# One decoder layer on eight cores: three products in column halves, the padding mask on VectorE, a narrower last product

## The chip, the cores and the metric

The kernel runs on the 8 cores of one Trainium2 chip. Each core computes the 64 tokens whose number is congruent to its own number modulo 8. The cores exchange nothing: what all of them need (keys and values) each computes for itself, and each reads the whole weight stream from HBM. The metric is the device time of the slowest core in microseconds; lower is better.

## The reference

One layer of a decoder trunk with 512 tokens and 1024 channels, all in float32. Cut to what the change touches:

```python
u = rms_norm(h, norm_mix)
...
y_a = o_a @ w_out_a            # dilated window attention, 4 head slots
y_b = o_b @ w_out_b            # gated linear attention
y_c = o_c @ w_out_c            # sparse attention: indexer, top 128 keys, 12 heads
g_a, g_b, g_c = split(sigmoid(u @ w_gate + b_gate), 3)
h = h + (g_a * y_a + g_b * y_b + g_c * y_c) @ w_o
f = rms_norm(h, norm_ffn)
h = h + (silu(f @ w_ffn_gate) * (f @ w_ffn_up)) @ w_ffn_down
e = rms_norm(h, norm_ple)
h = h + sigmoid(e @ w_ple_gate) * (p_i @ w_ple_proj)
```

Scores of the window attention are masked where a key lies before the start of the sequence.

## The kernel before

**Layout.** A core's own 64 tokens by 1024 channels are kept as 128 partitions by 512 columns: partition 0 to 63 holds channels 0 to 511, partition 64 to 127 the same tokens' channels 512 to 1023. `own_part` (line 1103) makes one block of a product `tokens @ weights` in that form: for each chunk of 128 input channels two matmuls with 64-column stationary operands (the tokens, turned), the one into partitions 0 to 63 and the other into 64 to 127 of a PSUM bank, each over up to 512 weight columns. The trace shows each float32 matmul as two records. A product's result is turned back by transposes (`turn`, line 1141), so that the next product can use it as stationary operand.

**Weights.** `weight_blocks` cuts all weights into blocks of at most 1 MB. They lie in HBM as one stream in the order of use. SyncE's program loads block after block into 9 ring buffers and 8 pages (places that earlier stages have left); each load waits until the former user of its place is done. The whole stream is some 95 MB for each core.

**Order.** Nothing is planned at run time. Each engine has its program written out by hand and meets the others at semaphores: `full_at(name)` says that TensorE has filled the bank of `name`, `free_of(name)` that its reader is done. Banks rotate: PROJ (three banks) over the products, TURN (two) over the transposes, SCORE (three) over the rest.

**The places of the change.**
- Window scores: `sa` and `sb` (lines 1281 to 1288). After each score product a small matmul (lines 1282 and 1287) adds the padding mask with an identity matrix. VectorE then adds the bias tables `table_a` and takes the row minimum in one custom operation (line 910). The tables come by DMA from GpSimd's queue. VectorE otherwise works there on the top-k rounds (lines 849 and 850).
- Sparse attention: for each pair p of heads TensorE makes the scores `sc{p}`, VectorE adds the table (line 910), ScalarE takes the exponential (line 655), VectorE normalises (lines 985 and 986), TensorE turns the result (`sparse_turn`), and ScalarE copies it out (line 650). `sc_` has two buffers, so VectorE waits for the turn of p-2 before it writes the scores of p. At p = 3 VectorE also takes up the linear attention's result (lines 1010 to 1017).
- Merge: `yc` is TensorE's last branch product (24 records). VectorE multiplies it by its gate and adds it to `merged` in two halves (lines 1048 and 1051), TensorE turns `merged` (line 1430), ScalarE copies it to `mT` (line 669), and the product `wo` starts.
- Residual sums: `wo` is added to `x_own` (line 1062), turned, multiplied by the norm's gain into `fT` (line 1058), and `fg0` starts. The same happens after `down` (lines 1077 and 1058) ahead of `pg0`. Beside this ScalarE squares h, and TensorE joins the two half sums (line 1437).
- End: `pg0` and `pg1`, 256 columns each. ScalarE takes the sigmoid (line 695), VectorE multiplies by `ple` and adds h (lines 1085 and 1086), and SyncE stores.

## Time and profile before

| | |
|---|---|
| median of 2 runs | 350.82 us (350.71 to 350.93) |
| the profiled execution | 352.66 us, its span 350.9 us |
| spans of cores 0 to 3 | 315.2, 318.8, 344.8, 345.5 us |
| spans of cores 4 to 7 | 350.6, 350.9, 348.2, 350.3 us |
| TensorE matmul busy, core 5 | 331.0 us, 94% |
| VectorE, ScalarE, GpSimd busy | 105.3, 80.4, 17.3 us |
| HBM read | 99.53 MB, 285 GB/s over the span |

The trace is of core 5, the slowest; other cores are named where they are meant. The span runs from the first to the last instruction; the execution's own time has 1.8 us around it. A busy TensorE isn't TensorE at full speed: the granted clock is given as a share of 2.4 GHz, and matmul durations follow it. Times of a row are microseconds from the span's start.

### The profile page before, as it was taken

To read this page: it belongs to the slowest core of one execution; us is meant where nothing else is said; L and a number is where in the kernel's file an instruction comes from. 1 tells how busy PE (TensorE), PEld (TensorE's weight loads), DVE (VectorE), ACT (ScalarE), POOL (GpSimd) and SP (SyncE) were. 2 spreads that over 40 slices of the span, in tenths; PEclk is the share of its full clock that TensorE was granted. 3 is DMA by queue.
4 is the path that set the end of the run, shared out by engine and by line. 5 is a ranking of instruction groups with operands and counts; after the bars stand their busy time and mean duration, and the time that the engine had idled before them with its cause. 6 is when DMAs were issued, how large, how long until landed. Compare 5 with 4: busy or idle time off the path is not lost.

```text
span 350.9 us, 3554 instructions; the slowest of 8 cores (315.2 to 350.9 us)
## 1 busy us (share of the span) xinstructions
PE 331.0 (94%) x1417; PEld 150.8 (43%) x1417; DVE 105.3 (30%) x242; ACT 80.4 (23%) x137; POOL 17.3 (5%) x32
## 2 busy tenths in 40 slices
PE   8899939999999999999999999899898999999985
PEld 4795312423334334565695444435223323433343
DVE  1530201295175041890364113471301010100011
ACT  4702021832030102400204153344002001110021
POOL 1030000002400000000403000000000000000000
PEclk9999977888888888888888888889989988888888
DMA  7999999999999899628899987979999999999970
GB/s 191 338 323 331 328 338 323 355 283 306 256 244 301 243 302 311 229 106 233 199 319 306 324 279 239 293 247 284 311 347 334 335 345 350 339 344 347 300 246 30
DMA packets 17047, 100.51 MB, mean 286 GB/s; under 512 B 2696, under 2 KB 3208, under 8 KB 6664
## 3 DMA queue, kind: packets, MB, share of 16 engines
q1 hardware_dynamic: 14256, 95.59, 83.9%
q0 software_dynamic: 1024, 2.30, 3.7%
q10 hardware_dynamic: 1752, 2.41, 2.3%
q8 instruction: 11, 0.18, 0.2%
q14 instruction: 4, 0.03, 0.0%
HBM read 99.53 MB, written 0.40 MB: 285 GB/s over the span
## 4 chain that ended last, share of the span: by engine, by line
PE 93%; DVE 3%; issue 2%; ACT 1%; POOL 0%; DVEq 0%; POOLq 0%
PE bank L1110 46%; PE bank L1127 14%; PE bank L1137 5%; PE bank L1145 4%; PE bank L1164 4%; PE bank L1349 3%; PE bank L1302 3%; PE bank L1368 2%; PE bank L1151 2%; PE bank L1225 2%; PE bank L1268 1%; PE bank L1393 1%; ACT gl L542 1%; PE bank L1326 1%; PE bank L1281 1%
## 5 line engine op out<-in xcount | busy, mean ns | idle before, releaser
L1110 PE MATMUL bank<-ring,uo 128*64 128x512 f32 x192 | 52.8, 699 | 0.0
L1127 PE MATMUL bank<-u,ring 128*128 128x512 f32 x96 | 50.2, 684 | 0.0
L1127 PEld LDWEIGHTS bank<-u,ring 128*128 128x128 f32 x96 | 20.3, 216 | 28.7 <-issue 28.7
L1110 PEld LDWEIGHTS bank<-ring,uo 128*64 128x64 f32 x192 | 14.4, 155 | 33.0 <-issue 32.8
L1110 PE MATMUL bank<-ring,fT 128*64 128x512 f32 (+1 forms) x112 | 26.2, 616 | 0.3 <-DVE fT L1058 0.3
L1110 PE MATMUL bank<-page,fT 128*64 128x512 f32 (+1 forms) x80 | 20.4, 653 | 0.0
L1137 PE MATMUL bank<-ring,u 128*128 128x256 f32 (+1 forms) x48 | 17.2, 524 | 0.0
L1072 DVE SCALAR_TENSOR_TENSOR hid<-bank,st,silu_g 128x512 f32<-128x512 f32 (+1 forms) x3 | 2.1, 706 | 44.1 <-PE bank L1110 44.1
L1110 PEld LDWEIGHTS bank<-ring,fT 128*64 128x64 f32 x112 | 8.5, 150 | 15.7 <-issue 15.3
L1164 PE MATMUL bank<-u,ring 128*128 128x128 f32 (+1 forms) x128 | 14.7, 274 | 0.6 <-DVE st L742 0.6
L1164 PEld LDWEIGHTS bank<-u,ring 128*128 128x128 f32 (+1 forms) x128 | 14.3, 174 | 0.8 <-issue 0.8
L1137 PEld LDWEIGHTS bank<-ring,u 128*128 128x128 f32 x48 | 10.7, 223 | 6.6 <-issue 5.4
L1110 PE MATMUL bank<-page,hidT 128*64 128x512 f32 x48 | 13.4, 701 | 0.0
L524 ACT COPY bk<-bank 128x512 f32<-128x512 f32 x4 | 2.3, 587 | 41.1 <-PE bank L1127 41.1
L1110 PEld LDWEIGHTS bank<-page,fT 128*64 128x64 f32 x80 | 6.3, 155 | 12.3 <-issue 12.3
L1302 PE MATMUL bank<-ring,u 128*128 128x256 f32 x32 | 11.5, 470 | 0.0
L1110 PE MATMUL bank<-ring,hidT 128*64 128x512 f32 x40 | 11.4, 699 | 0.0
L849 DVE MAX8 st<-score 128x8 f32<-128x512 f32 x16 | 11.1, 691 | 0.3
L850 DVE MATCH_REPLACE8 score<-st,score 128x512 f32<-128x512 f32 x16 | 10.8, 675 | 0.0
L1349 PE MATMUL bank<-xn,attz 128*64 128x512 f32 x40 | 10.7, 701 | 0.0
L684 ACT COPY hidT<-bank 128x512 f32<-128x512 f32 (+1 forms) x3 | 1.7, 551 | 38.5 <-PE bank L1145 38.5
L459 POOL DMA_DIRECT2D table_c<-scratch x12 | 6.2, 536 | 77.9 <-PE bank L1268 77.9
(251 smaller groups left out, 379.7 us busy)
## 6 DMA issues: line engine op xcount, KB each, us to landing
ring<-w_stream SPq DMA_DIRECT2D x56, 1024.0 KB, 11.9
page<-w_stream SPq DMA_DIRECT2D x25, 1024.0 KB, 12.7
ring<-w_stream SPq DMA_DIRECT2D x6, 768.0 KB, 14.5
page<-w_stream SPq DMA_DIRECT2D x3, 768.0 KB, 15.7
x_tok<-x SPq DMA_DIRECT2D x4, 512.0 KB, 9.5
table_c<-scratch POOLq DMA_DIRECT2D x12, 128.0 KB, 5.1
ring<-w_stream SPq DMA_DIRECT2D x1, 864.0 KB, 7.4
gate<-b_gate ACTq DMA_DIRECT2D x6, 128.0 KB, 13.6
```

Of the source, the lines that this page charges most:

```text
L849: for ins in (lambda: dve.max(top8, score[:, :]), lambda: dve.match_replace(score[:, :], top8, score[:, :], TAKEN)):
L850: lambda: dve.match_replace(score[:, :], top8, score[:, :], TAKEN)):
L1110: last = pe.matmul(dst[OWN * a:OWN * a + OWN, 0:w], lhs(k), view[:, kk, w * a:w * a + w], start=(k == 0), stop=(k == kc - 1))
L1127: last = pe.matmul(dst[0:m, :], block_view(n)[:, k, c0:c0 + m], u[:, k, :], start=(k == 0), stop=(k == KD - 1))
L1137: last = pe.matmul(dst, lhs(k), block_view(n)[:, kk, 0:w], start=(k == 0), stop=(k == KD - 1))
L1145: last = pe.transpose(dst[:, P * i:P * i + P], src[:, P * i:P * i + P], ident)
L1151: pe.matmul(psum("ut0")[:, 0:WARM], aq_bd[:, 0, 0, :, :].rearrange("p a i -> p (a i)"), aq_bd[:, :, :, :, :].rearrange("p j b a i -> p (j ...
L1164: last = pe.matmul(psum(name)[0:m, P * tb:P * tb + P], block_view(n)[:, k, c0:c0 + m], u[:, k, P * tb:P * tb + P], start=(k == 0), stop=(k ...
L1225: last = pe.matmul(dst[o:o + HD, :], lhs(n, r), rhs[r, :], start=True, stop=stop)
L1302: last = pe.matmul(dst[:, 256 * (tb - 2):256 * (tb - 1)], u[:, k, P * tb:P * tb + P], block_view(n)[:, k, 0:256], start=(k == 0), stop=(k ...
L1349: last = pe.matmul(dst[side][OWN * b:OWN * b + OWN, :], attz[:, tb, q, :, :].rearrange("p h i -> p (h i)"), xn[tb][:, S * half:S * half + ...
L1368: last = pe.matmul(dst[OWN * a:OWN * a + OWN, GV * i:GV * i + GV], auT[k // 4][:, k % 4, 2 * a + i, :], block_view(n)[:, kk, GV * a:GV * a ...
```

## The change

Five things are changed; all else is as before.

1. The padding mask. The small matmuls of lines 1282 and 1287 and the two casts of their operands are gone. VectorE adds the mask to the last columns of the tables `table_a` instead, in four small additions ahead of `topk(4)`; for these it now waits for the tables there.
2. `normalise(2)` of the sparse attention comes ahead of VectorE's wait for the turn of pair 1, and no longer behind the scores of pair 3.
3. `yc`, `wo` and `down` are each made in two column halves of 256 in two PSUM banks. The chunks of the last two blocks are done first for half 0, then for half 1, and the transposes of half 0 of the result stand between the two last blocks of half 1. VectorE's sums, the turns, and the copies to `mT`, `fT` and `eT` are in halves too.
4. The chunks of input channels of `wo`, `fg`, `fu` and `pg` are taken in the order 0, 1, 4, 5, 2, 3, 6, 7, so that the first four need only the front half of the turned operand. The weight stream is laid out in the same order.
5. The last products are 384 and 128 columns wide, no longer 256 and 256; the blocks of the last megabytes change with them.

```diff
+PG_JOBS = ((0, 384, (2, 2, 2, 2)), (384, 128, (6, 2)))
+K_ORDER = (0, 1, 4, 5, 2, 3, 6, 7)
...
-    plain("wo", "w_o", 0, 1024)
+    plain("wo", "w_o", 0, 1024, ks=K_ORDER)
     for i, (c0, w) in enumerate(FF_JOBS):
-        plain(f"fg{i}", "w_ffn_gate", c0, w)
-        plain(f"fu{i}", "w_ffn_up", c0, w)
+        plain(f"fg{i}", "w_ffn_gate", c0, w, ks=K_ORDER)
+        plain(f"fu{i}", "w_ffn_up", c0, w, ks=K_ORDER)
     plain("down", "w_ffn_down", 0, 1024, FF // P)
-    column_half("pg0", "w_ple_gate", 0, (4, 4))
-    column_half("pg1", "w_ple_gate", 256, (4, 3, 1))
+    for i, (c0, w, chunks) in enumerate(PG_JOBS):
+        column_part(f"pg{i}", "w_ple_gate", c0, w, chunks)
...
-            act.wait_ge(*full_at("mt"))
-            act.copy(mT[:, :, :, :], psum("mt")[:, :].rearrange("p (j a i) -> p j a i", j=4, a=2)).then_inc(
-                free_of("mt"), 1)
-            act.wait_ge(sem["h_done"], 1)
+            for e in range(2):
+                act.wait_ge(*full_at(f"mt{e}"))
+                act.copy(mT[:, 2 * e:2 * e + 2, :, :], psum(f"mt{e}")[:, 0:256].rearrange("p (j a i) -> p j a i", j=2, a=2)
+                         ).then_inc(free_of(f"mt{e}"), 1)
+            act.wait_ge(free_of("wo1"), use_of["wo1"] + 1)
...
+            dve.wait_ge(sem["tables_a_in"], 16 * 12)
+            for p in range(2):
+                for at_, c0, n in ((S, 0, 8), (S + P, 8, 2)):
+                    dve.tensor_tensor(table_a[p][:, at_ - n:at_], table_a[p][:, at_ - n:at_],
+                                      bass.AP(tensor=pads.tensor, offset=pads.offset + c0 + n - 1,
+                                              ap=[pads.ap[0], [-1, n]]), ALU.add).then_inc(sem["padded_a"], 1)
             topk(4)
-            dve.wait_ge(sem["tables_a_in"], 16 * 12)
+            dve.wait_ge(sem["padded_a"], 4)
...
+                if p == 3:
+                    normalise(2)
                 if p >= 2:
                     dve.wait_ge(*full_at(f"ptc{p - 2}"))
                 negated(sc_[p % 2][:, :], psum(f"sc{p}")[:, :], table_c[p][:, :], S - 1, 1, S, st_(C_MIN + p)).then_inc(
                     free_of(f"sc{p}"), 1)
                 dve.wait_ge(free_of(f"sc{p}"), use_of[f"sc{p}"] + 1)
                 dve.tensor_copy(st_(SINK), st_(ZERO)).then_inc(sem["sc_ready"], 1)
-                if p >= 1:
+                if p in (1, 2, 4, 5):
...
+                r, name = slice(S // 2 * half, S // 2 * half + S // 2), f"yc{half}"
+                dve.wait_ge(*full_at(name))
+                dve.tensor_tensor(gate[2][:, r], gate[2][:, r], psum(name)[:, 0:256], ALU.mult).then_inc(free_of(name), 1)
...
-            def turned(turn, gain, dst):
-
-                dve.wait_ge(*full_at(turn))
-                src = psum(turn)[:, :].rearrange("p (j a i) -> p j a i", j=4, a=2)
-                g = gains[:, gain:gain + 8].rearrange("p (j a) -> p j a", a=2).unsqueeze(3).to_broadcast([P, 4, 2, OWN])
-                dve.tensor_tensor(dst[:, :, :, :], src, g, ALU.mult).then_inc(free_of(turn), 1)
+            def residual(name, base, turn, gain, dst):
+
+                for e in range(2):
+                    c = slice(256 * e, 256 * e + 256)
+                    dve.wait_ge(*full_at(f"{name}{e}"))
+                    dve.tensor_tensor(h[:, c], base[:, c], psum(f"{name}{e}")[:, 0:256], ALU.add).then_inc(
+                        free_of(f"{name}{e}"), 1)
+                    dve.wait_ge(*full_at(f"{turn}{e}"))
+                    src = psum(f"{turn}{e}")[:, 0:256].rearrange("p (j a i) -> p j a i", j=2, a=2)
+                    g = gains[:, gain + 4 * e:gain + 4 * e + 4].rearrange("p (j a) -> p j a", a=2).unsqueeze(3)
+                    dve.tensor_tensor(dst[:, 2 * e:2 * e + 2, :, :], src, g.to_broadcast([P, 2, 2, OWN]), ALU.mult
+                                      ).then_inc(free_of(f"{turn}{e}"), 1)
 
             dve.wait_ge(sem["x_own_in"], 16)
-            dve.wait_ge(*full_at("wo"))
-            dve.tensor_tensor(h[:, :], x_own[:, :], psum("wo")[:, :], ALU.add).then_inc(free_of("wo"), 1)
-            dve.wait_ge(free_of("wo"), use_of["wo"] + 1)
-            dve.tensor_copy(st_(SINK), st_(ZERO)).then_inc(sem["h_done"], 1)
-            turned("ft", V_FFN, fT)
+            residual("wo", x_own, "ft", V_FFN, fT)
...
-                pe.matmul(dst[:, :], bd(aq_bd, j0, a0), k0[p][:, :], start=True, stop=False)
-                end(f"sa{p}", pe.matmul(dst[:, 0:8], ident_r[:, :], pads_r[:, 0:8], start=False, stop=True))
+                end(f"sa{p}", pe.matmul(dst[:, :], bd(aq_bd, j0, a0), k0[p][:, :], start=True, stop=True))
                 dst = begin(f"sb{p}")
                 if p == 0:
                     pe.wait_ge(free_of("k1t"), use_of["k1t"] + 1)
-                pe.matmul(dst[:, 0:P], bd(aq_bd, j1, a1), k1T[:, p, :], start=True, stop=False)
-                pe.matmul(dst[:, 0:2], ident_r[:, :], pads_r[:, 8:10], start=False, stop=True)
+                pe.matmul(dst[:, 0:P], bd(aq_bd, j1, a1), k1T[:, p, :], start=True, stop=True)
...
+            def halves_part(name, lhs, kc, i, columns=(0, 1)):
+
+                blocks = BLOCK_OF[name]
+                if i == 0:
+                    begin(f"{name}0")
+                    begin(f"{name}1")
+                k0 = sum(BLOCKS[n][0] for n in blocks[:i])
+                pe.wait_ge(*weights_at(blocks[i]))
+                view, n = block_view(blocks[i]), BLOCKS[blocks[i]][0]
+                for e in columns:
+                    for kk in range(n):
+                        for a in range(2):
+                            c = S * a + 256 * e
+                            last = pe.matmul(psum(f"{name}{e}")[OWN * a:OWN * a + OWN, 0:256], lhs(k0 + kk),
+                                             view[:, kk, c:c + 256], start=(k0 + kk == 0), stop=(k0 + kk == kc - 1))
+                    if k0 + n == kc:
+                        end(f"{name}{e}", last)
+                if k0 + n < kc and 1 in columns:
+                    last.then_inc(sem["w_used"], 1)
+
+            def halves_product(name, lhs, kc, turn_front, first=0):
+
+                count = len(BLOCK_OF[name])
+                for i in range(first, count - 2):
+                    halves_part(name, lhs, kc, i)
+                for e in range(2):
+                    for i in (count - 2, count - 1):
+                        halves_part(name, lhs, kc, i, (e,))
+                        if e == 1 and i == count - 2:
+                            turn_front()
+
+            def turn_half(name, src, e, ready):
+
+                pe.wait_ge(*ready)
+                dst = begin(f"{name}{e}")
+                for i in range(2):
+                    last = pe.transpose(dst[:, P * i:P * i + P], src[:, 256 * e + P * i:256 * e + P * i + P], ident)
+                end(f"{name}{e}", last)
+
+            halves = lambda tile: lambda k: tile[:, K_ORDER[k] % 4, K_ORDER[k] // 4, :]
             for i in range(2):
                 pe.wait_ge(free_of(f"oc{i}"), use_of[f"oc{i}"] + 1)
-            own_product("yc", lambda k: ocT[:, k, :], 6, S)
-            halves = lambda tile: lambda k: tile[:, k % 4, k // 4, :]
-            dst = begin("mt")
-            for i in range(4):
-                pe.wait_ge(sem["merged_done"], 2 + i // 2)
-                last = pe.transpose(dst[:, P * i:P * i + P], merged[:, P * i:P * i + P], ident)
-            end("mt", last)
-            pe.wait_ge(free_of("mt"), use_of["mt"] + 1)
-            own_product("wo", halves(mT), KD, S)
+            halves_product("yc", lambda k: ocT[:, k, :], 6, lambda: turn_half("mt", merged, 0, (sem["merged_done"], 2)))
+            turned_front = lambda name: pe.wait_ge(free_of(f"{name}0"), use_of[f"{name}0"] + 1)
+            turned_back = lambda name: pe.wait_ge(free_of(f"{name}1"), use_of[f"{name}1"] + 1)
+            turned_front("mt")
+            halves_part("wo", halves(mT), KD, 0)
+            turn_half("mt", merged, 1, (sem["merged_done"], 3))
+            halves_part("wo", halves(mT), KD, 1)
+            turned_back("mt")
+            halves_product("wo", halves(mT), KD,
+                           lambda: turn_half("ft", h, 0, (free_of("wo0"), use_of["wo0"] + 1)), first=2)
 
             def join_halves(name, ss):
                 pe.wait_ge(sem["h_sq"], 1 if name == "hs" else 2)
                 end(name, pe.matmul(begin(name)[:, 0:1], pair, st_(ss), start=True, stop=True))
 
-            pe.wait_ge(sem["h_done"], 1)
-            turn("ft", h[:, :], 4)
+            turned_front("ft")
+            own_part("fg0", halves(fT), KD, S, 0)
+            turn_half("ft", h, 1, (free_of("wo1"), use_of["wo1"] + 1))
+            own_part("fg0", halves(fT), KD, S, 1)
             join_halves("hs", H_SS)
-            pe.wait_ge(free_of("ft"), use_of["ft"] + 1)
+            turned_back("ft")
 
             def turn_hidden(i):
                 pe.wait_ge(sem["hid_done"], i + 1)
                 turn(f"hidt{i}", hid[i % 2][:, :], FF_JOBS[i][1] // 256)
 
             for i, (_, w) in enumerate(FF_JOBS):
-                own_product(f"fg{i}", halves(fT), KD, w // 2)
+                for part in range(0 if i else 2, len(BLOCK_OF[f"fg{i}"])):
+                    own_part(f"fg{i}", halves(fT), KD, w // 2, part)
                 if i:
                     turn_hidden(i - 1)
                 own_product(f"fu{i}", halves(fT), KD, w // 2)
@@ -1458,19 +1503,25 @@
                 k -= 8 * job
                 return hidT[:, job, k % per, k // per, :]
 
-            for i, n in enumerate(BLOCK_OF["down"]):
+            down = BLOCK_OF["down"]
+            for i, n in enumerate(down[:-2]):
                 if i == 1:
                     turn_hidden(2)
                 for job in range(3):
                     if 8 * job in range(2 * i, 2 * i + BLOCKS[n][0]):
                         pe.wait_ge(free_of(f"hidt{job}"), use_of[f"hidt{job}"] + 1)
-                own_part("down", hidden_tile, FF // P, S, i)
-            pe.wait_ge(sem["h_done"], 2)
-            turn("et", h[:, :], 4)
+                halves_part("down", hidden_tile, FF // P, i)
+            halves_product("down", hidden_tile, FF // P,
+                           lambda: turn_half("et", h, 0, (free_of("down0"), use_of["down0"] + 1)), first=len(down) - 2)
+            turned_front("et")
+            for i in range(2):
+                own_part("pg0", halves(eT), KD, PG_JOBS[0][1], i)
+            turn_half("et", h, 1, (free_of("down1"), use_of["down1"] + 1))
             join_halves("es", E_SS)
-            pe.wait_ge(free_of("et"), use_of["et"] + 1)
-            own_product("pg0", halves(eT), KD, S // 2)
-            own_product("pg1", halves(eT), KD, S // 2)
+            turned_back("et")
+            for i in range(2, 4):
+                own_part("pg0", halves(eT), KD, PG_JOBS[0][1], i)
+            own_product("pg1", halves(eT), KD, PG_JOBS[1][1])
```

TensorE around the merge (a row is a run of like matmuls; `ocT` is the operand of `yc`, `gate` is `merged`, `mT` the operand of `wo`). Before:

```order
L1110 MATMUL bank<-page_162,ocT 64x512 x4
L1110 MATMUL bank<-page_163,ocT 64x512 x4
L1110 MATMUL bank<-page_164,ocT 64x512 x4
L1430 MATMUL bank<-consts,gate_80 128x128 x4
L1110 MATMUL bank<-ring_51,mT 64x512 x4
L1110 MATMUL bank<-page_159,mT 64x512 x4
```

And in the changed kernel:

```order
L1437 MATMUL bank<-page_160,ocT 64x256 x8
L1437 MATMUL bank<-page_161,ocT 64x256 x4
L1437 MATMUL bank<-page_162,ocT 64x256 x4
L1437 MATMUL bank<-page_161,ocT 64x256 x4
L1460 MATMUL bank<-consts,gate_78 128x128 x2
L1437 MATMUL bank<-page_162,ocT 64x256 x4
L1437 MATMUL bank<-ring_51,mT 64x256 x8
L1460 MATMUL bank<-consts,gate_78 128x128 x2
L1437 MATMUL bank<-page_157,mT 64x256 x8
```

The four transposes stood behind all of `yc` and ahead of all of `wo`; now two of them stand ahead of the last piece of `yc` (its last block, second column half), and two behind the first block of `wo`.

TensorE from the last block of `down` (operand `hidT`) to the last products (`eT`). Before:

```order
L1110 MATMUL bank<-ring_56,hidT 64x512 x4
L1145 MATMUL bank<-consts,h 128x128 x4
L1437 MATMUL bank<-st,consts 128x1
L1110 MATMUL bank<-ring_57,eT 64x256 x8
L1110 MATMUL bank<-ring_54,eT 64x256 x8
L1110 MATMUL bank<-ring_55,eT 64x256 x8
L1110 MATMUL bank<-ring_53,eT 64x256 x6
L1110 MATMUL bank<-page_158,eT 64x256 x2
```

And in the changed kernel:

```order
L1437 MATMUL bank<-page_155,hidT 64x256 x4
L1437 MATMUL bank<-ring_56,hidT 64x256 x4
L1437 MATMUL bank<-page_155,hidT 64x256 x4
L1460 MATMUL bank<-consts,h 128x128 x2
L1437 MATMUL bank<-ring_56,hidT 64x256 x4
L1114 MATMUL bank<-ring_57,eT 64x384 x4
L1114 MATMUL bank<-ring_54,eT 64x384 x4
L1460 MATMUL bank<-consts,h 128x128 x2
L1479 MATMUL bank<-st,consts 128x1
L1114 MATMUL bank<-ring_55,eT 64x384 x4
L1114 MATMUL bank<-ring_53,eT 64x384 x4
L1114 MATMUL bank<-page_156,eT 64x128 x12
```

The last two blocks of `down` are done by halves, two transposes of h stand inside them, and the other two behind half of `pg0`, with the join of the sums (operand `st`) right behind.

VectorE in the sparse stage, the rows ahead of its copy of the linear attention's result (ISA is the custom operation of line 910). Before:

```order
L910 ISA sc_132,st<-bank,table_c_128 128x512
L910 ISA st 128x1
L1002 COPY st<-st 128x1
L985 RECIPROCAL st<-st 128x1
L986 TENSOR_SCALAR sc_131<-sc_131,st 128x512
L1010 COPY o_tok<-bank 128x512
```

And in the changed kernel:

```order
L990 RECIPROCAL st<-st 128x1
L991 TENSOR_SCALAR sc_129<-sc_129,st 128x512
L909 ISA sc_130,st<-bank,table_c_126 128x512
L909 ISA st 128x1
L1009 COPY st<-st 128x1
L1017 COPY o_tok<-bank 128x512
```

The normalisation of pair 2 (RECIPROCAL and TENSOR_SCALAR) stood between the scores of pair 3 and the copy; now it stands ahead of the scores of pair 3.

## Rows read from the trace of the kernel before

**Rows 1.** Cores: span, mean granted TensorE clock, three of eight.

```profile
core 0: 315.2 us, clock 0.978
...
core 2: 344.8 us, clock 0.888
...
core 5: 350.9 us, clock 0.850
```

**Rows 2.** Windows, core 5: busy by engine, granted clock, DMA share, GB/s.

```profile
64.50:225.50 161.00, 160.59 (x602) 76.02 (x600) 70.54 (x144) 39.59 (x66) 13.31 (x25) 0.81 0.88 268
226.00:228.50 2.50, 1.19 (x12) 0.63 (x12) 2.40 (x7) 1.56 (x4) 0.00 (x0) 1.00 0.98 321
228.50:232.00 3.50, 3.50 (x16) 0.77 (x8) 2.79 (x9) 0.98 (x4) 0.00 (x0) 0.51 0.91 316
232.00:252.00 20.00, 19.55 (x116) 8.46 (x112) 6.41 (x16) 6.21 (x10) 0.00 (x0) 1.00 0.89 272
256.00:259.00 3.00, 3.00 (x10) 0.92 (x8) 0.00 (x0) 0.00 (x0) 0.00 (x0) 0.50 0.96 311
259.50:276.00 16.50, 15.05 (x72) 5.23 (x70) 1.53 (x3) 3.16 (x6) 0.00 (x0) 1.00 0.99 341
276.30:336.00 59.70, 59.66 (x247) 19.79 (x243) 2.58 (x6) 4.01 (x6) 0.00 (x0) 0.81 1.00 337
```

**Rows 3.** Timeline of the sparse stage: start, length, idle before and releaser.

```profile
226.77 0.49 DVE L986 TENSOR_SCALAR sc<-sc,st 128x512 f32<-128x512 f32 x1
...
227.31 0.66 PE L1145 MATMUL bank<-consts,sc 128*128 128x128 f32 x4 [1.68 <-DVE sc L986]
...
229.27 3.24 PE L1110 MATMUL bank<-ring,uo 128*64 128x512 f32 x8
...
231.69 0.49 DVE L986 TENSOR_SCALAR sc<-sc,st 128x512 f32<-128x512 f32 x1
```

**Rows 4.** Chain of waits around the merge: start, length, engine, output, line.

```profile
243.41 8.61 PE bank L1110 x40
...
252.14 0.43 DVE gate L1048
...
253.86 0.45 PE bank L1430 x2
...
254.34 0.60 ACT mT L669
...
254.97 8.81 PE bank L1110 x32
```

**Rows 5.** The same chain around both residual sums and at the end.

```profile
263.88 0.70 DVE h L1062
...
266.24 23.22 PE bank L1110 x96
...
314.80 21.19 PE bank L1110 x80
...
338.48 8.66 PE bank L1110 x64
...
347.15 0.49 ACT res L695
...
348.12 0.43 DVE res L1086
```

**Rows 6.** Groups by shape: busy, mean ns of one, idle before.

```profile
L1110 PE MATMUL bank<-page,ocT 128*64 128x512 f32 x24 | 5.3, 592 | 0.0
L1282 PE MATMUL bank<-pads_r,ident_r 128*128 128x8 f32 x2 | 1.3, 665 | 0.0
```

**Rows 7.** Waits of VectorE, core 5: total us, times, longest.

```profile
DVE sa L910 <- PE bank L1288: 13.9, 2, 13.4
```

**Rows 8.** Window after the last weights landed, core 5.

```profile
340.00:341.00 1.00, 1.00 (x12) 0.60 (x8) 0.00 (x0) 0.00 (x0) 0.00 (x0) 0.81 0.13 49
```

**Rows 9.** Waits of TensorE on core 2, which ran at full clock.

```profile
PE bank L1110 <- DMA ring<-w_stream: 3.9, 4, 1.6
```

63 lines of the change are left out of this document (25 added, 38 removed).

## The prediction

> **What bounds the kernel now.** I read the spans of the cores first [rows 1]. The slow cores differ from the fast ones by TensorE's clock: core 0 has a mean of 0.978 and ends at 315.2 us, core 5 has 0.850 and ends at 350.9. The windows of core 5 [rows 2] show what that mean is made of. From 64.5 to 225.5 the granted clock is 0.81 and TensorE is busy without a gap; from 226 it is 1.00 but for two stretches at 1.2 GHz (0.51 and 0.50); from 276.3 on it is 0.81 again. TensorE is busy in nearly all of these windows, and VectorE in 2.6 of the last 59.7 us. So a microsecond comes off the end if TensorE waits less, does less, or gets a better clock. The timeline and the chain of waits show where it waits in the changed stages: 1.68 us for a normalisation in the sparse stage [rows 3], then three places where a product is finished and the next can't start until VectorE, TensorE's transposes, and ScalarE or VectorE again have handled its whole result [rows 4, 5]. There is a second limit close behind: DMA share is 0.99 to 1.00 from 259.5 to 336 [rows 2], 0.13 at 340 to 341 [rows 8]. Core 2, at full clock late in the kernel, ends at 344.8 [rows 1] and waited 3.9 us for weights in the ring buffers alone [rows 9].
>
> The sum is made against core 5's span of 350.9 us. The profiled execution took 352.66, that is 1.8 more than its span; the median of the runs shown is 350.82, so a typical span is some 349.0. I subtract the same microseconds from the median.
>
> **The change, part by part.** At the clock of 1.00, 24 records of `yc` take 5.32 us [rows 6], of which I put 0.2 to the last one's tail: 0.853 us for a pair of matmuls (4 records) of 512 columns. At 0.81 it is 21.19 us for 80 records of `down` [rows 5], so 1.05 for a pair. A block is two pairs; one column half of a block is 0.85 or 1.05 us. This is the cover that each half gets.
>
> *Padding mask.* TensorE loses four small matmuls. The two of line 1282 last 665 ns each [rows 6], mostly latency beside their neighbours. Their removal is worth nothing if the weight loads hide, and at most 2 x 0.67 = 1.3 us. I take 0.5, since those of line 1287 are shorter still. VectorE's four additions and the earlier wait for the tables cost nothing: it waited 13.4 us in one piece for the window scores right behind this place [rows 7], and four operations of the size of its small ones are under 1 us. If that cover were gone, the price would be that microsecond.
>
> *Normalisation of pair 2.* It now runs while TensorE makes values, so the two turns of pairs 1 and 2 follow on each other and the 1.68 us [rows 3] go. Not all of it is won. Next TensorE needs the normalisation of pair 3, which ended at 232.18 (231.69 + 0.49) and stands behind the linear attention's result on VectorE. That chain begins earlier only by the normalisation that left it, 0.49 us plus its reciprocal's issue. The product of `gate2` at 229.27 took 3.24 us because the clock was at 1.2 GHz there [rows 2, 3]; as VectorE was late anyway, that cost nothing. Gain 0.5, between 0 and 1.7.
>
> *Merge.* Before: `yc` ends at 252.02 (243.41 + 8.61), `wo` starts at 254.97 [rows 4]. With the tail of 0.2 it is a gap of 3.1 us, 0.4 of it transposes. After: the first transposes can go 1.14 us after the end of half 0 (the first half's two operations of 0.43 from 252.14 on, and the hops). Under this lie 0.85 us of half 1, so 0.4 to 0.5 are waited. From the transposes to the copied front half is 0.45 [rows 4] + about 0.4 (the whole copy is 0.60) and 0.1 of hops; the last piece of `yc` covers it. The second pair of transposes stands behind 1.7 us of `wo`, which covers 1.14. New gap 0.9 with transposes: 2.2 us saved.
>
> *The slow stretch behind the merge.* From 255.8 to 259.2 the clock is at 1.2 GHz [rows 2]. The 32 records of `wo` took 8.81 us [rows 4]; at full clock they would be 8 x 0.853 + 0.2 = 7.0. What the engine did before it: it waited nearly all of 252 to 255. If that gap shrinks to some 0.5 us of idleness, the fall should go with it: 1.8 us saved, 0 if it stays.
>
> *`wo` to `fg0`.* Before 263.78 to 266.24, with the tail 2.65 us. After: h of half 0 needs about 0.12 + 0.43 us, covered by 0.85; transposes and gain 0.45 + 0.43 + hops, covered by transposes and 0.85; half 1 is covered by a block of `fg0` on each side. Left are 0.4 of transposes and 0.2 for the join. 2.0 saved.
>
> *`down` to `pg0`.* Before 335.99 to 338.48 [rows 5], 2.7 with the tail. The front is covered as above (1.05 us each). But here the turn of half 1, the join and the wait for its gain follow with no product between: from the start of the transposes 0.45 + 0.43 + 0.1 = 1.0, beside 0.45 of TensorE's own work, so 0.5 is waited. 1.5 saved.
>
> *Splitting.* 36 chunks of `yc`, `wo` and `down` need 36 more pairs of weight loads and matmuls. The 256-column products `pg` took 8.66 us for 64 records [rows 5], 16 pairs at 0.53 against half of 1.05: +0.005 each, 0.2 us in all; if each extra pair cost a full 0.02 more, 0.7. The products of 128 columns are half as long again and have no row; I put 0.1 on them, 0 to 0.5.
>
> *End.* ScalarE's sigmoid (0.49) and VectorE's two operations (0.43 each) [rows 5] run on half the columns. By the difference of 0.70 for 512 [rows 5] and 0.43 for 256 columns, VectorE gives back 2 x 0.13, ScalarE some 0.08. 0.3 saved.
>
> TensorE's sum: 0.5 + 0.5 + 2.2 + 1.8 + 2.0 + 1.5 + 0.3 - 0.3 = 8.5 us, a span of 342.4.
>
> **But the weights don't come that early.** In core 5 the last ones land at about 340.1 [rows 8], and DMA was saturated for 80 us before, so TensorE's speed moves them little: perhaps 0.5 us, through the places that are freed sooner before 240. The last block holds two chunks of 128 columns, 0.5 us of product and 0.2 of tail, and behind the product's end lie 3.4 us (348.12 + 0.43 less 347.13 is 1.4, less 0.3 for the narrow end, and 2.35 from there to the span's end). 339.7 + 0.7 + 3.4 = 343.8 at the earliest; the block ahead of it, of six chunks, lands 0.8 us earlier (0.26 MB at 337 GB/s [rows 2]) and takes 1.6, which puts the end at 344.6. With some jitter of the stream I take 344.9: 6.0 us less than before.
>
> **Forecast:** a span of 344.9 and a time of **344.8 us** (350.82 - 6.0), 1.7% less. TensorE then waits for weights near the end, which it doesn't on core 5 now. Its own range is 343.8 to 346.3.
>
> **Rivals.**
>
> *The 0.81 clock stays on through the middle.* On this core it was 0.81 up to 225.5 and 1.00 from 226 [rows 2], in the very idle time of 1.68 us ahead of 227.31 that the change takes away [rows 3]. If it goes on while the load does, the 35.5 us of products between 232 and 276 (19.55, 15.05 and the small windows) cost 1/0.81 - 1 = 0.235 more, 8.3 us. From 8.5 saved, less 8.3, and another 1.8 if a stretch at 1.2 GHz falls on `ya` and `yb`: **352.4 us, slower than before**. It decides at 225 to 232: there the changed kernel must still be idle enough for the clock to be given back. For it: the clock rose in an idle spell. Against it: TensorE will now idle some 2 us before the turn of pair 3, later but longer. The Trainium skill ("TensorE: Matmul & The Clock Gate", Part 1) says that a peak-current limiter takes a whole die to 13/16 once a third core of it runs dense matmuls and holds it while the load lasts. By that rule the gaps that are filled here keep the limit on, and the time is this rival's. The trace agrees with the level of 0.81, but not with the whole die: core 0 kept 0.978 beside core 2 on its die with 0.888 [rows 1]. 8%.
>
> *The limit comes back earlier.* It returned at 276 after 17 us of dense products. Without the gaps it might return at 250: 22 us of products at 0.81, 5.2 us. 8.5 - 5.2 leaves 347.5 us. 13%.
>
> *The slow stretch moves.* At 228.5 to 232 it was free. If it comes after the new idle time, on `ya` and `yb`, it costs 1.7 us and delays the freeing of places, so that the weights end about 1.5 us later: 346.3 us. 15%.
>
> *The weights aren't the limit.* If the stream ends earlier than I think, TensorE's sum holds: 350.82 - 8.5 = 342.3 us. Core 2 speaks against it. 15%.
>
> **How the numbers follow.** The forecast has 45%. 4% are left for savings under 1 us, because the halves are handed over more slowly than their rows say, or the change doesn't cover what it should. The range takes the fourth rival's value as its lower end and reaches above the second rival's, as far as a half-won sum (350.8 - 1.7 = 349.1) with its clock undecided: 342.2 to 349.8. 2% is about what a measurement of this kernel can tell from no change; that is 343.8 and 357.8 us. Faster by more: the fourth rival and the forecast's lower edge, 0.18. Slower by more needs the first rival and a further slow stretch, 0.03. Within: 0.79.
>
> **What would show it.** Right: no wait for lines 985 and 986's normalisation between the turns of pairs 1 and 2; idle time around the merge of about 0.5 us, none around `fg0`, 0.5 ahead of the second half of `pg0`; a clock of 1.00 from the merge to about 276; DMA waits of 1 to 3 us in `down` or `pg`. Wrong: a clock of 0.81 between 232 and 270; a granted 0.5 in `ya` or `yb`; no DMA waits and an end below 343; `pg` at more than 0.3 us for a pair of 128 columns.

## The result: 0.5% less, where 1.7% was forecast

In 43 executions of the changed kernel and 41 of the kernel before, the medians are 347.81 and 351.9 us. In some executions of either kernel the cores of one pair or one die (0 to 3 or 4 to 7) show a lower granted clock than the others and the time is some per cent longer; such executions are left out of every ratio here, but not of these two medians. The ratio is 0.9947, with a 95% interval of 0.9924 to 0.997: a gain of 0.5%, or 1.9 us. Forecast were 344.8 us and 6.0 us less. The time lies in the forecast range of 342.2 to 349.8, but the gain is a third of the forecast one.

The medians themselves lie 4.1 us apart: 34 of the 41 executions of the kernel before took over 350 us, and 7 of the 43 of the changed kernel. On the chip of b_again the kernel before stayed under 350 us in 17 of 23. Whether the change has a part in that difference, or only the chips, these runs don't show.

The profiled execution of the changed kernel took 347.89 us. Its cores (two of eight; span and mean granted TensorE clock):

```profile
core 0: 340.0 us, clock 0.890
...
core 7: 346.1 us, clock 0.888
```

The three different clocks of [rows 1] are absent in this execution: all eight cores stand at 0.883 to 0.897. What that mean is made of shows in the windows of core 7, the slowest (start and end, length, busy us and count of TensorE, its weight loads, VectorE, ScalarE, GpSimd, then granted clock, DMA share and GB/s):

```profile
64.00:225.50 161.50, 161.09 (x610) 76.03 (x608) 72.11 (x154) 39.80 (x68) 13.29 (x25) 0.81 0.83 271
...
230.90:234.50 3.60, 3.60 (x11) 0.76 (x10) 2.06 (x7) 1.40 (x3) 0.00 (x0) 0.53 0.82 335
234.50:252.00 17.50, 16.84 (x125) 9.35 (x126) 4.41 (x9) 4.74 (x6) 0.00 (x0) 1.00 0.76 240
252.20:260.10 7.90, 7.90 (x70) 4.82 (x68) 1.69 (x4) 0.37 (x1) 0.00 (x0) 1.00 1.00 327
260.20:276.00 15.80, 15.80 (x76) 5.33 (x74) 1.65 (x4) 3.16 (x6) 0.00 (x0) 1.00 0.99 343
276.30:336.00 59.70, 49.64 (x327) 23.32 (x325) 2.94 (x7) 4.73 (x8) 0.00 (x0) 0.97 1.00 338
336.00:340.00 4.00, 3.60 (x24) 1.53 (x22) 0.42 (x1) 1.75 (x3) 0.00 (x0) 1.00 0.86 315
340.00:344.00 4.00, 2.59 (x36) 1.75 (x32) 1.62 (x4) 0.95 (x2) 0.00 (x0) 1.00 0.18 69
```

Three things differ from [rows 2]. The 1.2 GHz stretch behind the merge is gone: `wo` (252.2 to 260.1) runs at 1.00. There is one at 230.9 to 234.5 instead (0.53). And behind 276.3 the clock stands at 1.00 but for a second stretch at 1.2 GHz from about 330 on, behind the waits named below (mean 0.97), yet TensorE is busy for only 49.64 of 59.70 us, where the kernel before was busy for 59.66. DMA share is 1.00 there. TensorE's waits (total us, times, longest) name the reason:

```profile
PE bank L1437 <- DMA page<-w_stream: 6.1, 5, 1.9
PE bank L1437 <- DMA ring<-w_stream: 4.0, 3, 2.0
```

Line 1437 is the product in column halves, here `down`. It waits 10.1 us for weights; 1 to 3 had been forecast. The chain of waits (start, length, engine, output, line, records) runs through the weight stream. The load that TensorE waited for last landed at 340.93, and the last product of 32 records follows:

```profile
280.25 28.02 DMA page<-w_stream
308.31 1.97 PE bank L1437 x16
310.28 30.65 DMA page<-w_stream
341.06 1.98 PE bank L1114 x32
```

The merge itself became what the change says. In this timeline (start, length, engine, line, operation, output<-input; in brackets the idle time before and its releaser) the first transposes start at 250.95 under the last piece of `yc`, after 0.22 us of idleness, and `wo` starts at 252.23:

```profile
246.24 4.49 PE L1437 MATMUL bank<-page,ocT 128*64 128x256 f32 x40
...
250.95 0.44 PE L1460 MATMUL bank<-consts,gate 128*128 128x128 f32 x2 [0.22 <-DVE gate L1057]
251.31 1.08 PE L1437 MATMUL bank<-page,ocT 128*64 128x256 f32 x8
...
252.23 1.90 PE L1437 MATMUL bank<-ring,mT 128*64 128x256 f32 x16
```

In the sparse stage the wait of 1.68 us ahead of pair 2's turn [rows 3] is gone, but pair 3's turn now waits 2.52, and `ya`, which belongs to the chain, takes 3.56 us in the 1.2 GHz stretch:

```profile
230.36 0.66 PE L1149 MATMUL bank<-consts,sc 128*128 128x128 f32 x4 [2.52 <-DVE sc L991]
...
230.94 3.56 PE L1114 MATMUL bank<-page,oaT 128*64 128x512 f32 x8
```

### The profile page after: what moved, and what is told of

It is laid out like the page before. It is cut to its first block, busy times and chain, and to the rows that moved or that the text cites. A ratio compares the mean times of both kernels' runs of the same rounds, so it can differ in the third digit from the quotient of the medians.

```text
span 346.1 us, 3848 instructions; the slowest of 8 cores (340.0 to 346.1 us)
## 1 busy us (share of the span) xinstructions
PE 320.3 (93%) x1557; PEld 155.9 (45%) x1557; DVE 105.7 (31%) x246; ACT 80.2 (23%) x138; POOL 17.3 (5%) x32
## 2 busy tenths in 40 slices
DMA packets 17192, 100.52 MB, mean 290 GB/s; under 512 B 2712, under 2 KB 3224, under 8 KB 7192
## 4 chain that ended last, share of the span: by engine, by line
PE 73%; DMA 20%; ACT 2%; DVE 2%; issue 1%; SPq 0%; DVEq 0%
PE bank L1114 26%; DMA page<-w_stream 17%; PE bank L1131 14%; PE bank L1141 5%; PE bank L1437 4%; PE bank L1149 3%; PE bank L1350 3%; PE bank L1168 3%; PE bank L1303 3%; DMA x_tok<-x 3%; PE bank L1369 3%; PE bank L1229 1%; PE bank L1272 1%; PE bank L1394 1%; ACT gl L542 1%
## 5 line engine op out<-in xcount | busy, mean ns | idle before, releaser
L1114 PE MATMUL bank<-ring,uo 128*64 128x512 f32 x192 | 51.6, 684 | 0.0
L1114 PE MATMUL bank<-ring,fT 128*64 128x512 f32 (+1 forms) x112 | 23.6, 557 | 0.0
L1437 PE MATMUL bank<-page,hidT 128*64 128x256 f32 x96 | 12.7, 406 | 6.1 <-DMA page<-w_stream 6.1
L1114 PE MATMUL bank<-page,fT 128*64 128x512 f32 (+1 forms) x80 | 17.1, 561 | 0.0
L1437 PE MATMUL bank<-ring,hidT 128*64 128x256 f32 x80 | 10.4, 398 | 4.0 <-DMA ring<-w_stream 4.0
L1114 PEld LDWEIGHTS bank<-ring,fT 128*64 128x64 f32 x112 | 7.8, 137 | 12.3 <-issue 12.1
L1437 PEld LDWEIGHTS bank<-page,hidT 128*64 128x64 f32 x96 | 6.8, 142 | 11.2 <-DMA page<-w_stream 7.3
```

The lines of the kernel that those rows point to most:

```text
L1114: last = pe.matmul(dst[OWN * a:OWN * a + OWN, 0:w], lhs(k), view[:, kk, w * a:w * a + w], start=(k == 0), stop=(k == kc - 1))
L1437: last = pe.matmul(psum(f"{name}{e}")[OWN * a:OWN * a + OWN, 0:256], lhs(k0 + kk), view[:, kk, c:c + 256], start=(k0 + kk == 0), stop=(k0 ...
```

## The experiments

Two theories stood against each other. **Stream:** in usual executions the end of both kernels is set by the landing of the last weights, so TensorE's gain turns into waiting. **TensorE:** the kernel before is ended by TensorE at the reduced clock of [rows 2], and the change gained less there than its sum said. Where the cores of one chip ran at different granted clocks throughout, I compare median core spans at one granted clock. The kernels with half loads leave out half of the late weights; their output isn't the reference's.

### The kernel before, once more (b_again)

No edit.

> The kernel before, unchanged, to see where its clock stands in a usual execution. Theory W (the weight stream is the floor of both kernels): the 0.81 clock that returned at 276 us in the first trace is missing here, TensorE then waits for weights near the end in this kernel too, by 3 to 6 us, and the span is about 347 to 348. Rival C (the clock sets the end of this kernel): the clock is 0.81 again from about 276 on, TensorE waits for no weights, and the span is 349 to 351.

Measured: 348.49 us, ratio 0.9998 (0.9971 to 1.0026), and a profile of an execution of 348.38 us, span 346.6 on core 1. It is not like that of core 5 in [rows 2]:

```profile
276.30:336.00 59.70, 53.07 (x269) 19.06 (x267) 4.11 (x9) 6.47 (x11) 0.00 (x0) 1.00 1.00 337
336.00:340.00 4.00, 3.09 (x28) 1.68 (x26) 0.71 (x2) 0.48 (x2) 0.00 (x0) 1.00 0.88 363
340.00:344.00 4.00, 3.00 (x28) 1.69 (x24) 0.56 (x2) 0.47 (x1) 0.00 (x0) 1.00 0.13 45
```

The clock is 1.00 here where it was 0.81, and TensorE is idle for 6.6 of 59.7 us. Its waits and the end of its chain say for what:

```profile
PE bank L1110 <- DMA ring<-w_stream: 3.3, 4, 1.5
PE bank L1110 <- DMA page<-w_stream: 2.8, 2, 1.4
...
305.28 33.86 DMA ring<-w_stream
339.28 3.74 PE bank L1110 x32
```

So the kernel before already ends with the stream in a usual execution, as the first theory expected (waits of 3 to 6 us; the span is 0.4 us below its 347 to 348). The load that ends at 339.14 isn't the last one: two smaller ones land behind it while the last product runs. The DMA share falls from 0.88 to 0.13 at 340, as it does in the changed kernel (0.86 to 0.18).

### Half the bytes at the end, in both kernels (a_less, b_less)

```diff
+                if n >= BLOCK_OF["down"][0]:
+                    src, size = src[:, 0:size // 2], size // 2
```

Of every block from `down` on, half the weights are loaded; all products still run.

> The changed kernel, but each load of the blocks of down and pg brings only the first half of its bytes (7.8 MB less of 95, the products take what lies there). Theory W: TensorE's waits for weights vanish and the span falls by the 8 to 10 us that it waited, to 336 to 338. Rival (TensorE's own work and hand-overs bound the changed kernel, the waits only took the place of others): under 3 us less.

> The kernel before with the same half loads of down and pg. Theory W: it has some 5 to 6 us more idle time of its own than the changed kernel, so with the weights early it stands that much behind it: span 342 to 344, and faster than the kernel before by 4 to 6 us. Rival C: no change against the kernel before, 0 to 1 us.

Measured: 0.9621 (0.9588 to 0.9655) for the changed kernel and 0.9709 (0.9673 to 0.9744) for the one before. Neither waits for weights. Taking 7.86 MB off the stream (100.52 to 92.66) makes the changed kernel 3.3% faster than it was and the kernel before 2.9%, with all of TensorE's work left in and the granted clocks where they were (0.883 to 0.9). That bears the stream theory out for both. Its sizes were off: the spans of the slowest cores are 333.3 us, where 336 to 338 was expected, and 337.6, where it was 342 to 344. So the kernel before gained some 10 us and not 4 to 6, and the two stand 4.3 us apart.

### Two more places for the stream, changed kernel (a_pages)

```diff
-                 (offset_of["v0"], (full_at("oa1"),), done("v0_1") + 0.4)]
+                 (offset_of["v0"], (full_at("oa1"),), done("v0_1") + 0.4),
+                 (late[0], (full_at("bv"),), done("bv") + 0.95),
+                 (late[4], (full_at("obt"), (free_of("sc5"), use_of["sc5"] + 1)), done("ya") + 0.9)]
```

> The changed kernel with two more 1 MB places for weights in the memory that u leaves (from the end of bv on and from the turn of obt on), so that the stream stands still less at 204 to 240 us. Theory W: the last weights land 1 to 2.5 us earlier and the time falls by as much. Rival (TensorE bounds): no change.

Measured: 343.9 us, ratio 0.9843 (0.9811 to 0.9874), output whole. That is 1.0% below the changed kernel's ratio, some 3.6 us, where 1 to 2.5 were expected. The windows of the changed kernel, core 7, and below them of this one, core 1, show where its 4.6 us of span (346.1 to 341.5) come from:

```profile
220.00:232.00 12.00, 9.48 (x62) 4.60 (x60) 7.94 (x25) 4.59 (x11) 0.00 (x0) 0.89 0.98 302
232.00:236.00 4.00, 3.56 (x16) 1.17 (x12) 1.67 (x7) 1.40 (x3) 0.00 (x0) 0.68 0.49 207
236.00:250.00 14.00, 14.00 (x104) 7.61 (x106) 3.15 (x7) 3.78 (x4) 0.00 (x0) 1.00 0.81 255
```

```profile
220.00:232.00 12.00, 9.52 (x62) 4.55 (x60) 7.98 (x23) 4.59 (x11) 0.00 (x0) 0.88 0.96 313
232.00:236.00 4.00, 3.78 (x16) 1.33 (x12) 1.60 (x8) 1.40 (x3) 0.00 (x0) 0.68 1.00 346
236.00:250.00 14.00, 13.79 (x102) 7.50 (x104) 3.38 (x7) 3.78 (x4) 0.00 (x0) 1.00 1.00 326
```

Length times GB/s gives 8.02 MB between 220 and 250 in the changed kernel and 9.70 MB here. At 337 GB/s the 1.68 MB are 5.0 us. Up to 220 the two had moved the same (281 GB/s in both), and behind 250 both are saturated, so a hole in the stream ahead of 250 is paid in full at the end.

One window alone doesn't tell that, though. The same sum for b_again, core 1, gives 8.59 MB (336, 45 and 313 GB/s in the three windows), 0.57 MB more than the changed kernel, or 1.7 us. But up to 220 that core had moved less (278 GB/s over 220 us against 281, so 0.66 MB), and the last loads, of 256 KB, landed together: issued at 311.06 in the changed kernel and at 310.95 in b_again, they took (KB, us from issue to landing; first changed, then b_again)

```profile
page<-w_stream SPq DMA_DIRECT2D x1, 256.0 KB, 30.5
page<-w_stream SPq DMA_DIRECT2D x1, 256.0 KB, 30.7
```

and so landed at 341.6 and 341.7. The medians over the eight cores are 338.9 and 339.3. The change moved the end of the stream by 0.5 us at most.

### Cores at full clock (b_pages, a_pages_nonorm, al_nonorm, b_pages2, a_best, al_nonorm2, al_last256)

b_pages and b_pages2 are the kernel before with the two places. a_pages_nonorm and a_best are the changed kernel with the two places and this part undone, al_nonorm and al_nonorm2 the same on a_less:

```diff
-                if p == 3:
-                    normalise(2)
...
-                if p in (1, 2, 4, 5):
+                if p >= 1:
                     normalise(p - 1)
```

> The kernel before, with two more places of 1 MB for the weight stream (free after the values product and after oc0's inputs), the same two that a_pages adds to the changed kernel. Theory W (both kernels end with the weight stream): the stream gets ahead here as it did there, the waits for weights shrink from some 6 us and the ratio to the kernel before is 0.985 to 0.991; what the change itself is worth on top of the places is then a_pages (0.984) over this one, 0.993 to 0.999, as small as it was without them, if both still wait for weights late. Rival (the change's gain on TensorE is real and was only covered by the stream): this kernel gains nothing from the places because TensorE is already nearly as late as the stream, ratio 0.995 to 1.000, and a_pages stands 1.1 to 1.6% below it.

> a_pages with one part of the change undone: the normalisation of pair 2 stands behind the eviction of pair 3 again, as in the kernel before. Theory S (the shorter wait ahead of the turn of pair 2 and the longer one ahead of pair 3 moved the 1.2 GHz stretch from gate2's last block, where DVE was waited for anyway, onto ya, on the path): the wait of about 1.7 us comes back ahead of gate2's last block, that block takes 2 to 3.2 us and ya 1.94, everything behind comes 0.8 us sooner, and as the weight stream is still waited for at the end the ratio is 0.981 to 0.984. Rival (the 1.2 GHz stretch comes wherever the sparse stage ends, whatever the order): ya stays at 3.0 to 3.6 us and the ratio rises to 0.985 to 0.987.

> a_less (the changed kernel that loads only half the bytes of the down and last product's weights) with the same part of the change undone, so that TensorE's own time shows. a_less had 0.962. Theory S: from the turn of pair 1 to the product of oc0 11.4 us instead of 12.2, ratio 0.958 to 0.961. Rival: ya stays slow, 12.7 us, ratio 0.963 to 0.965.

> The kernel before with the two more places for the weight stream again, beside a_best. b_pages had, where the granted clock of a core was 0.87 to 0.91, a median core span of 342.0 us against 341.2 of the kernel before in the same call: nothing gained. If the places give the kernel before nothing (TensorE's own work ends as late as the stream did), the ratio is 0.993 to 1.000, and the change has its gain on TensorE where the stream is early: a_pages (0.984) over this one 0.985 to 0.991. If the stream alone ends both kernels, 0.985 to 0.991 here and 0.993 to 0.999 between the two.

> The changed kernel with two more places for the weight stream and the normalisation of pair 2 behind the eviction of pair 3 again (a_pages_nonorm once more). There gate2's last block had taken the 1.2 GHz stretch and ya its 1.94 us. Against the kernel before: theory S with the stream still waited for at the end, 0.978 to 0.984; if the order of the normalisation decides nothing, 0.984 to 0.987.

> The changed kernel with half the bytes of the down and last product's weights and the normalisation of pair 2 behind the eviction of pair 3 again. a_less, with the normalisation early, had 0.962. Theory S: ya at 1.94 us, 0.8 us sooner to the product of oc0, 0.958 to 0.961. Rival (the early normalisation is worth the 0.5 us that it removes ahead of the turn of pair 2): 0.963 to 0.965.

The two chips of these runs had some cores at 0.96 and more beside others at 0.90, and the slowest core sets the time, so most ratios say little (a_best: 0.9951, 0.9886 to 1.0016), and the ranges that the expectations give for them can't be judged. What they expect of `ya` came: 1.94 us on all eight cores of a_pages_nonorm, al_nonorm, a_best and al_nonorm2. The median core spans at 0.96 and more do:

```
                              first chip       second chip
kernel before                 317.6 (52 cores) 320.9 (76)
before, two places            317.6 (40)       320.3 (20)
changed, two places, no norm  316.9 (52)       320.3 (72)
changed, half loads, no norm  304.0 (44)       305.4 (40)
```

At full clock neither the places alone nor the places with the change are worth more than 0.7 us, and fewer bytes are worth 13 to 15. The changed kernel as it stands wasn't run on these chips. A first attempt at undoing the narrow last product, al_pg256, gave no result. The windows of a_best, core 1, show a stream with next to no hole left for places to fill:

```profile
100.00:140.00 40.00, 40.00 (x126) 19.35 (x125) 23.45 (x43) 7.95 (x11) 0.00 (x0) 1.00 1.00 337
140.00:160.00 20.00, 19.98 (x107) 12.21 (x106) 10.89 (x36) 3.12 (x6) 4.11 (x8) 1.00 0.87 246
160.00:200.00 40.00, 38.91 (x247) 21.17 (x245) 16.36 (x45) 15.51 (x29) 2.95 (x5) 1.00 1.01 324
200.00:260.00 60.00, 58.22 (x346) 25.36 (x348) 15.71 (x40) 13.63 (x26) 0.00 (x0) 0.97 1.00 337
260.00:312.00 52.00, 39.87 (x286) 19.88 (x283) 2.94 (x7) 3.55 (x6) 0.00 (x0) 1.00 1.00 334
```

The Trainium skill ("Perfetto Trace Analysis", Engine Utilization) gives 358 GB/s as one core's share of HBM bandwidth when both cores of a pair use it. The same page ("Identifying the Most-Contended Engine") tells to judge DMA by that and not by busy share. The trace agrees with the figure as an upper bound: its best long stretches reach 337, 94% of it. An estimate from that page, 100.52 MB at 358 GB/s, is 281 us.

At 0.895 to 0.912 the two chips contradict each other: 341.2 before, 340.1 with the places and 338.1 for a_pages_nonorm on one; 340.9, 338.6 and 340.9 for a_best on the other. That mean doesn't tell when a core was throttled, so nothing is concluded from it.

al_last256 is a_less with the last product in 256 and 256 columns:

```diff
-PG_JOBS = ((0, 384, (2, 2, 2, 2)), (384, 128, (6, 2)))
+PG_JOBS = ((0, 256, (2, 2, 2, 2)), (256, 256, (4, 3, 1)))
```

> The changed kernel with half the bytes of the down and last product's weights, and its last product in two times 256 columns instead of 384 and 128 (blocks of 2, 2, 2, 2 and of 4, 3, 1 chunks). a_less had, from the last block's start to the last addition's end, a chain of 0.37 us ScalarE and 0.29 and 0.29 us VectorE behind the last matmul; b_less 0.47, 0.42 and 0.42. So 0.3 to 0.5 us later: ratio 0.963 to 0.964. Rival: worth nothing, since behind 384 columns the sigmoid and products of VectorE end only 0.3 us ahead of those of the last 128: 0.962.

Its ratio isn't comparable either. In the traces, from the start of the first scaling of `eT` to the last addition's end, it takes 10.42 to 10.44 us on all eight cores, against 10.05 to 10.06 in al_nonorm2: 384 and 128 are worth 0.37 us once the weights are there.

### The terms on TensorE, on one chip (al2, bl2, al_nonorm3, al_mask)

All with half loads. al2 and bl2 are a_less and b_less, al_nonorm3 is al_nonorm. al_mask puts the mask back on TensorE:

```diff
-                end(f"sa{p}", pe.matmul(dst[:, :], bd(aq_bd, j0, a0), k0[p][:, :], start=True, stop=True))
+                pe.matmul(dst[:, :], bd(aq_bd, j0, a0), k0[p][:, :], start=True, stop=False)
+                end(f"sa{p}", pe.matmul(dst[:, 0:8], ident_r[:, :], pads_r[:, 0:8], start=False, stop=True))
```

> The changed kernel with half the bytes of the down and last product's weights (a_less once more, as the base of this call). a_less had a median core span of 330.9 us at granted clocks of 0.885 to 0.895. At 0.96 and more, by al_nonorm2 and al_last256, 305.3 us.

> The kernel before with the same half loads (b_less once more). b_less had a median core span of 335.5 us at 0.885 to 0.895, 4.6 more than a_less, and 311.5 at 0.96 and more (2 cores). If the change's own part on TensorE is about 6 us (merge and fg0 5.5, last product 1.5, end 0.5, less 0.8 for ya and 0.7 for the halves), core spans at one clock stand 5 to 7 us above al2's, ratio of the two 1.015 to 1.022. If it is as small as the ratios of the first call said, 3 us, 1.009.

> al2 with the normalisation of pair 2 behind the eviction of pair 3 again. Theory S (the early normalisation moves the 1.2 GHz stretch onto ya): 0.8 us below al2 at granted clocks under 0.91, where pair 2's turn was waited for; at 0.96 and more, where some cores take the stretch on ya and others do not, 0 to 1 us below. Rival (the removed wait is worth its 0.5 us): 0.5 us above al2.

> al2 with the padding mask added by TensorE again (four narrow matmuls of full-rate float32 kind in the scores of the first pairs) instead of by four additions of VectorE. If the prediction's term is right, 0.5 us above al2 at one clock. If the four additions on VectorE, or the wait for the tables ahead of them, take it back, 0.

*The whole change.* al2 has 0.9589 (0.9532 to 0.9645). Four of bl2's six executions had cores at granted clocks of 0.84 or 0.85 and took over 351 us; the other two took 339.78 and 339.94, where al2's median without such cores is 334.8. At granted clocks of 0.885 to 0.895 the median core span is 335.8 us in bl2 (24 cores) and 331.4 in al2 (38): 4.4 us, after 4.6 in the first pair (5.0 if the cores at exactly 0.895 are counted). TensorE's part is real, but little more than half of the 8.5 forecast. I measured both traces between the same instructions, as medians over their cores: first product of `oc0` to first of `down`, and from there to the core's end.

```
                     oc0 to fg0   fg0 to down   oc0 to down   down to end
bl2                  29.83        39.31         69.14         32.82
al2                  24.18        40.25         64.43         31.37
```

al2's 64.43 is the same on all eight cores. bl2's goes from 67.44, on the one core where `wo` ran at full clock, to 69.16, where it met the 1.2 GHz stretch. So that stretch costs 1.7 us, and the merge and `fg0` together are worth 3.0.

*The normalisation.* al_nonorm3 has 0.9565 (0.9517 to 0.9613), median 333.99 us: 0.8 below al2. The intervals overlap, so the size rests on the traces. First al2, core 7, then al_nonorm3, core 5:

```profile
227.46 1.94 PE L1116 MATMUL bank<-ring,uo 128*64 128x512 f32 x8
231.84 0.65 PE L1151 MATMUL bank<-consts,sc 128*128 128x128 f32 x4 [2.44 <-DVE sc L993]
232.43 3.50 PE L1116 MATMUL bank<-page,oaT 128*64 128x512 f32 x8
```

```profile
227.00 0.66 PE L1149 MATMUL bank<-consts,sc 128*128 128x128 f32 x4 [1.68 <-DVE sc L993]
...
229.04 3.16 PE L1114 MATMUL bank<-ring,uo 128*64 128x512 f32 x8
232.12 0.66 PE L1149 MATMUL bank<-consts,sc 128*128 128x128 f32 x4
232.71 1.94 PE L1114 MATMUL bank<-page,oaT 128*64 128x512 f32 x8
```

With the normalisation early, a gap of 2.44 us stands ahead of pair 3's turn and `ya` behind it takes 3.50. With it late, the gap of 1.68 us stands ahead of pair 2's turn, the slow clock falls on `gate2`'s block (3.16), where VectorE was waited for anyway, and `ya` takes 1.94. `ya` takes 3.12 to 3.63 us on all eight cores of al2 and 1.94 on all eight of al_nonorm3, as on every core of the five other profiles of the changed kernel with the late order. From the first transpose of the sparse scores to the first product of `oc0` al2 takes 18.5 us on every core, al_nonorm3 17.6 to 18.1 and bl2 17.6 to 17.8. The early order costs 0.5 to 0.9 us by core, 0.8 by the medians above, instead of gaining 0.5. The forecast gain is there where the slow clock doesn't fall: on the three cores of al_mask whose `ya` took 1.94 the same stage takes 16.9 us, 0.7 less than al_nonorm3's shortest.

*The mask.* al_mask has 0.9618 (0.956 to 0.9676), median 335.1 against al2's 334.8. The intervals don't tell the two apart, but the traces do. First al_mask, then al2, each core 2, from the first window score to the product behind the scores:

```profile
169.08 1.32 PE L1285 MATMUL bank<-k,aq_bd 128*128 128x512 f32 x2
...
172.81 1.55 PE L1306 MATMUL bank<-ring,u 128*128 128x256 f32 x5
```

```profile
169.36 1.32 PE L1286 MATMUL bank<-k,aq_bd 128*128 128x512 f32 x2
...
172.67 1.55 PE L1305 MATMUL bank<-ring,u 128*128 128x256 f32 x5
```

It is 3.73 us with the small matmuls and 3.31 without, and TensorE doesn't idle in either. All eight cores of both traces show the same: the mask is worth 0.4 us of the forecast's 0.5.

### Places and whole weights, on a chip whose cores stood at 0.90 to 0.94 (b_pages3, a_pages2, a_best2)

> The kernel before with the two more places for the weight stream, once more, beside a_pages2 and a_best2 and hoping for a chip whose cores all run at 0.89 as in the first call. There the places gave the changed kernel 1.0% (0.9843 against 0.9947). If they give the kernel before less, because TensorE's own work then ends it, its ratio is 0.991 to 0.997 and a_pages2 stands 2 to 4 us below; if the stream alone decides, the ratio is 0.985 to 0.990 and a_pages2 1 to 2 us below.

> The changed kernel with two more places (a_pages once more): 0.981 to 0.988 at granted clocks of 0.89; at full clock, where the DMA engines show a share of 0.99 to 1.01 from 160 us to the end and more places can't make them move more, 0.997 to 1.001.

> a_pages with the normalisation of pair 2 behind the eviction of pair 3 again. At granted clocks of 0.89: al_nonorm3 stood 0.24% below al2, and the weights come only as fast as places get free, so 0.0 to 0.9 us below a_pages2 (0.980 to 0.987). At full clock 0.995 to 1.001.

On this chip the kernel before took 333.8 us (331.14 to 336.08, 11 executions). b_pages3 took 333.93, a_pages2 329.77 (327.95 to 330.25, 7) and a_best2 329.13 (326.84 to 331.55, 6): ratios of medians 1.000, 0.988 and 0.986. a_pages2's slowest is faster than the kernel before at its fastest. No interval goes with these. The places alone gave nothing, where 0.991 to 0.997 was expected: in b_pages3's slowest core the chain of waits has no transfer in it from 220 us on, and it ends with TensorE's products:

```profile
296.71 20.12 PE bank L1112 x80
319.23 8.81 PE bank L1112 x64
```

TensorE is the next limit there, and what the change takes off it comes through: 4.2 us between b_pages3 and a_pages2, close to the 4.4 to 4.6 of the half-load pairs. The changed kernel without the places wasn't run on this chip, so what they add to it here is open. a_pages and a_best2 beat both given kernels; whether a_best2's 0.6 us over a_pages2 is real these runs don't tell.

## Why the prediction was wrong

**The step that failed is the one from the weights' floor to a gain.** The floor was worked out as an end of the span, 344.9 us. An absolute floor turns into a time by adding what lies around the span, 1.8 us: 346.7. The prediction instead took the difference of 6.0 us to core 5's span of 350.9 and subtracted it from the median; 346.7 would have been 4.1 us less than that median. That span belonged to an execution whose clock was at 0.81 from 276 on [rows 2] and in which TensorE didn't wait for weights. b_again ended at a span of 346.6, with 6.1 us of such waits already. Against that, the same floor is a gain of 1.7 us, and the ratio gives 1.9 (350.82 x 0.0053). That these two agree is in part luck: the changed kernel's slowest core ended at 346.1, 1.2 us behind the floor and only 0.5 ahead of b_again's. The assumption "a typical span is some 349.0" hid it, and core 2, at 344.8 with 3.9 us of waiting [rows 1, 9], was the row that spoke against it.

The other steps, in the order of the prediction:

- *DMA is the floor.* Right, and stronger than told: 10.1 us of waits for 1 to 3. The floor's own terms were off by 1.2 us in all. The last weights landed at 341.6, not at 339.7. The prediction had read 340.1 off the DMA share of [rows 8], but the last load of that core, issued at 310.62, took 30.5 us and landed at 341.1. The 0.5 us that the stream was to gain don't show between the slowest cores (341.6 and 341.7) and do between the medians (338.9 and 339.3). Behind the last landing lie 4.5 us, where the prediction had 5.2 (344.9 less 339.7) and b_again has 4.9.
- *Mask, 0.5.* Right: 0.4.
- *Normalisation, gain 0.5.* Wrong in sign: 0.8 lost. The price of the wait was right (0.7 on cores without the slow clock); that the slow clock would stay where it cost nothing was the error. The prediction saw the mechanism and gave it 15% as its third rival, at 1.7 us (measured 1.6 on `ya`). That the weights would come 1.5 us later by it didn't happen. "A granted 0.5 in `ya`" stood among the signs against, and came on seven of eight cores.
- *Merge 2.2, slow stretch 1.8, fg0 2.0: 6.0 in all.* Measured 4.7 from `oc0` to `down`. The slow stretch was sized right (1.7); the merge and `fg0` brought 3.0 and not 4.2. `fg0` starts 5.65 sooner, but 0.94 comes back before `down`: the turn of the second half and the join now stand among the products. The halves' transposes were moved, not removed, and 1.3 us of the sum was too much.
- *`down` to `pg0` 1.5, end 0.3, splitting -0.3.* Measured 1.45 from `down` to the end, of which 0.37 for 384 and 128.
- *Sum, 8.5.* By stages 4.7 + 1.45 + 0.4 - 0.8 = 5.8; 4.4 to 5.0 by core spans. The rest of about 1 lies ahead of the sparse stage, where cores of one execution differ by over 3 us, and stays open.
- *Range.* Its upper end of 349.8 isn't the 349.1 that its sentence works out, and the time lies inside it although the gain was wrong.
- *First and second rival (0.81 stays on, or returns early).* Neither came in the profiled execution: 1.00 from 225.5 on but for two short stretches at 1.2 GHz, and no return of 0.81. The Trainium skill ("TensorE: Matmul & The Clock Gate", Part 1) says that the peak-current limiter takes a whole die and holds while the load lasts. The profile agrees with the level, 0.81 on all cores from 64 to 222 or later, but not with the rest: dense products from 252 to 300 ran at 1.00, and on other chips pairs of one die stood apart.

## What to carry to other kernels

A floor (here the landing of the last weights and the way behind it) is an absolute time: take from it only the end, and compare it with the end of an execution of the same clock, or the gain is counted from a state that is not the usual one. Ask of a profiled execution whether its clock and its waits are those of the median before its microseconds are subtracted from that median. And before moving a small operation so that a wait goes, look where the wait goes to: if what follows it is on the path, the slow clock behind the gap is paid there. And compare two streams by their last landing, not by one window or by the load that was waited for last, which needn't be the same block in both kernels.
